# A single-core hybrid attention layer: the inverse turned on VectorE in blocks of 32, modulation in six pieces, new orders

## The chip, the core and the metric

The kernel runs on one core of one Trainium2 chip. TensorE (PE) multiplies matrices and writes its results into PSUM, which has eight banks; VectorE (DVE), ScalarE (ACT) and GpSimd (POOL) work on SBUF, and the first two read and write PSUM here too; SyncE (SP) issues nearly all DMA transfers. Each engine works through its own queue of instructions in order, and waits on semaphores that other engines raise. The metric is the time of one execution on the device in microseconds (us). The median of several runs counts. Beside it there is one execution recorded by the hardware profiler, from which every row below is taken.

## The reference

One layer on x with 256 tokens of 1024 channels, all float32. The condition c gives shift, scale and gate; the normalised and modulated tokens h go through one input projection of 4104 columns; eight heads of causal attention and four heads of a gated delta rule (chunks of 64 tokens) work on the results, and an output projection, a norm and the gate close the layer.

```
mod = silu(c) @ ada_w + ada_b
shift, scale, gate = split(mod, 3)
h = rmsnorm(x, pre_norm_w) * (1 + scale) + shift
mq, mk, mv, mg, dq, dk, dv, dz, db, da = split(h @ w_in)
o_moba = softmax(causal(rope(mq) @ rope(mk).T / 8)) @ mv * silu(mg)      # 8 heads of 64
dq, dk, dv = silu(short_conv([dq, dk, dv], conv_w))                      # 4 taps
g, beta = -exp(a_log) * softplus(da + dt_bias), sigmoid(db)
# per head (4 of 128) and chunk (4 of 64 tokens), G = cumsum(g):
A = (beta*k @ k.T) * strict_lower(exp(G_i - G_j))
u, w = inv(I + A) @ (beta*v), inv(I + A) @ (beta*k*exp(G))
v_new = u - w @ state;  o = (q*exp(G)) @ state + (q @ k.T * decay) @ v_new
state = state * exp(G_last) + (k*exp(G_last - G)).T @ v_new
y = [o_moba, rmsnorm(o_dn, dn_norm_w) * silu(dz)] @ w_out
out = x + gate * rmsnorm(y, post_norm_w)
```

(With one block of 256 tokens, the selection of blocks in the reference leaves the causal attention within this block.)

## The kernel before

The large products work on float32 data that is split in two parts, a rounded high part and the rest, and each product is made as three matmuls: high by high, high by low, low by high (lines 1366 to 1368). The weights come in 44 **units**. Units 0 to 15 are w_qkv, two for each of the eight blocks k of 128 channels, 128x768 each; units 16 to 35 are w_rest, ten groups of columns (mq, mk, mg, dz and others), two **halves** to a group, 128x1024 each; units 36 to 43 are w_out. A unit is loaded by SyncE into a raw buffer, ScalarE makes the high part (`hi(n)`, line 548), and GpSimd or VectorE the low part (`lo(n)`, line 473 on GpSimd, line 928 on VectorE; the tuple `DVE_LO` says which units are VectorE's). Four buffers hold the split parts: `hi(n)` waits until TensorE has used unit n - 4. Five buffers hold raw data (a few units have buffers of their own in tiles that are free early, hence the names qkvs, cv, rot and early in the rows).

**Modulation** comes before everything: h for block k needs the shift and scale of its 128 channels, that is a sum over all 1024 channels of c. It is worked out in pieces of one or two k, `PIECES` gives (first k, number). For the pieces below `ROWS` = 2, TensorE multiplies c with the rows of ada_w (`mod_rows`, line 1382), ScalarE copies the sums (`rows_copy`) and TensorE turns them into columns; for the others VectorE adds up rows times c (`mod_sums`, lines 945 to 949), eight operations of 256 columns for each k of the piece, and TensorE only adds up over the partitions (`mod`, line 1429: products of one column). Then VectorE forms scale and shift (`modulate`), ScalarE applies them (`modulated`) and makes the high part of h (`h_hi`), VectorE the low part (`h_lo`, line 918). `qkv_products(n)` waits for the low part of the piece in which its k lies, and for the low part of unit n. `busy(b, n)` issues n products of ones that only keep TensorE at work.

**The inverse** of I + A, for 16 matrices of 64x64 (4 heads by 4 chunks; they are handled as two halves of the tokens, t = 0 and 1), is built by doubling blocks: tt holds the transposed inverse of the diagonal blocks of 2^l, and level l joins pairs of blocks. A level is z = A by the odd blocks of tt (`z_products`, line 1591), a mask (`mask_z` on VectorE, line 1077), x = the turned tt by z (`x_products`, line 1614), and a subtraction into tt (`merge` on VectorE, line 1090). At level 0 z is A itself, turned by a product with the identity (line 1589). The turned tt, tile `ti`, is made at each level from 1 to 5 by products with the identity (`t_turn`, line 1603, tile cst holds it) and copied out of PSUM by ScalarE (`ti_copy`). `w_products` and `u_products` then use tt.

Around it stand the steps of the attention by pairs m of heads: `scores(m)` (line 1710), `maxima(m)` on VectorE, `probs(m)` (exp) on ScalarE, `normalise(m)` on VectorE (line 1136), `p_turn(m)` (line 1717), `pT_copy(m)` on ScalarE, `pv(m)` on TensorE. `gate_sums(i, k0, k1)` on VectorE sums the gate's columns (line 1161: rows of the gate's weights times c), i is the half of the weights; `load_gate(1)` waits until the first half is used. `heads_lo(m)` (line 1149) makes low parts of the attention's outputs, `y_products(k, t)` is the output projection.

The order on every engine is written out by hand, as a list of calls at the end of each engine's block. DMA issues go by the list on SyncE.

## Time and profile before

| | |
|---|---|
| Median of 3 runs | 197.25 us (197.16 to 197.33) |
| Profiled execution | 198.94 us |
| Span of its instructions | 197.2 us |
| Mean granted TensorE clock in it | 0.974 of full speed |
| Busy in it: TensorE, VectorE, ScalarE, GpSimd | 186.4, 133.6, 104.3, 87.8 us |
| Moved by DMA | 38.43 MB, mean 195 GB/s |

The span runs from the first to the last instruction; the time of the execution has 1.7 us more around it. PE stands for matmuls and PEld for the loading of their stationary operand, which overlaps them. A number as 1.00 or 0.50 in the column of the clock is the clock granted to TensorE as a share of 2.4 GHz. Times in the rows are us from the start of the span. A short matmul's own length in the rows is longer than its distance to the next one, as they overlap in the pipeline: the distance of starts is what one costs. A float32 product of small tiles stands in the trace with two records for each instruction.

### The profile page before, as it was taken

The page shows a single profiled execution, that of the slowest core. Times are in us where ns is not written, and L with a number is a line of the kernel's source. Part 1 is how long each engine was busy: PE and PEld are TensorE (multiplying, and loading weights), DVE is VectorE, ACT ScalarE, POOL GpSimd, SP SyncE. Part 2 cuts the span into 40 slices and gives each one's busy share as a digit, 9 for nine tenths or more (in the row PEclk, how much of TensorE's full clock was granted, in tenths as well). Part 3 has the DMA queues.
Part 4 walks back from the last instruction along what each step waited for, and adds up shares of the span by engine and source line. Part 5 has one row for each costly group of instructions (what it writes and reads, how often), then busy time and mean ns, then how long its engine had stood idle before and what let it go on. Part 6 is the DMA issues. An engine that isn't in the chain of part 4 may idle for free.

```text
span 197.2 us, 4749 instructions
## 1 busy us (share of the span) xinstructions
PE 186.4 (95%) x1912; PEld 170.3 (86%) x1912; DVE 133.6 (68%) x313; ACT 104.3 (53%) x202; POOL 87.8 (45%) x48
## 2 busy tenths in 40 slices
PE   7989979999999989999999999999999999999970
PEld 6777869999999989998998999899998997888850
DVE  0368687662049988997695368589986869769264
ACT  2653454455458689885611942302976648456230
POOL 2052559486997727869000670620519700440000
PEclk9999966999999999999999999999999999999996
DMA  6999999999200741503980076051950504920022
GB/s 179 400 393 406 402 406 403 400 403 408 118 2 13 228 188 14 202 0 83 423 345 12 0 218 214 3 213 22 394 228 6 212 3 135 416 90 0 0 108 106
DMA packets 11527, 38.43 MB, mean 195 GB/s; under 512 B 1393, under 2 KB 1521, under 8 KB 10994
## 3 DMA queue, kind: packets, MB, share of 16 engines
q1 hardware_dynamic: 11362, 37.61, 50.8%
q10 hardware_dynamic: 144, 0.52, 0.8%
q8 instruction: 15, 0.25, 0.5%
q14 instruction: 6, 0.05, 0.1%
HBM read 37.08 MB, written 1.05 MB: 193 GB/s over the span
## 4 chain that ended last, share of the span: by engine, by line
PE 79%; DVE 11%; DMA 3%; ACT 2%; issue 1%; POOL 1%; DVEq 0%; POOLq 0%; ACTq 0%
PE bank L1366 17%; PE bank L1367 16%; PE bank L1368 16%; DVE cv L971 6%; DMA ada<-in_ada 3%; PE bank L1377 3%; PE bank L1614 3%; PE bank L1603 3%; PE bank L1591 2%; PE bank L1382 2%; PE bank L1710 2%; PE bank L1717 1%; PE bank L1561 1%; PE bank L1726 1%; PE bank L1429 1%
## 5 line engine op out<-in xcount | busy, mean ns | idle before, releaser
L473 POOL TENSOR_TENSOR wlo<-raw,whi 128x1024 fp32r<-128x1024 f32 (+1 forms) x27 | 61.8, 2305 | 71.4 <-ACT whi L548 71.4
L1366 PE MATMUL bank<-hhi,whi 128*128 128x256 f32 x224 | 66.0, 295 | 1.6 <-DVE hlo L918 1.2
L1367 PE MATMUL bank<-hhi,wlo 128*128 128x256 f32 x224 | 64.5, 288 | 0.0
L1368 PE MATMUL bank<-hlo,whi 128*128 128x256 f32 x224 | 64.5, 288 | 0.0
L1366 PEld LDWEIGHTS bank<-hhi,whi 128*128 128x128 f32 x224 | 44.0, 196 | 2.9 <-DVE hlo L918 1.9
L1367 PEld LDWEIGHTS bank<-hhi,wlo 128*128 128x128 f32 x224 | 44.1, 197 | 0.0
L1368 PEld LDWEIGHTS bank<-hlo,whi 128*128 128x128 f32 x224 | 44.1, 197 | 0.0
L548 ACT ACTIVATE whi<-raw 128x1024 fp32r<-128x1024 f32 (+1 forms) x33 | 32.9, 1026 | 18.9 <-PE bank L1368 16.4
L971 DVE SCALAR_TENSOR_TENSOR cv<-bank,convh,cv 128x255 f32<-128x255 f32 (+2 forms) x36 | 17.0, 480 | 9.0 <-ACT cv L613 7.9
L947 DVE SCALAR_TENSOR_TENSOR bank<-ada,sml,bank 128x512 f32<-128x512 f32 x18 | 13.6, 754 | 1.4 <-DMA ada<-in_ada 0.9
L1366 PE MATMUL bank<-whi,ohi 128*128 128x512 f32 x32 | 12.6, 393 | 0.0
L1368 PE MATMUL bank<-wlo,ohi 128*128 128x512 f32 x32 | 12.5, 390 | 0.0
L1367 PE MATMUL bank<-whi,olo 128*128 128x512 f32 x32 | 12.5, 390 | 0.0
L1161 DVE SCALAR_TENSOR_TENSOR accg<-ada,sml,accg 128x512 f32<-128x512 f32 x16 | 12.0, 750 | 0.5
L1366 PE MATMUL bank<-whi,hhi 128*128 128x256 f32 x32 | 9.3, 291 | 0.0
L487 POOL TENSOR_TENSOR rot<-rot,cst 128x512 f32<-128x512 f32 x4 | 4.4, 1091 | 10.7 <-issue 6.8
L657 ACT ACTIVATE ti<-bank 128x256 f32<-128x256 f32 x10 | 3.9, 386 | 9.9 <-PE bank L1603 9.5
L1367 PE MATMUL bank<-whi,hlo 128*128 128x256 f32 x32 | 9.0, 283 | 0.0
L1368 PE MATMUL bank<-wlo,hhi 128*128 128x256 f32 x32 | 9.0, 282 | 0.0
L1377 PE MATMUL bank<-ones 128*128 128x256 f32 x24 | 8.0, 499 | 1.1 <-DVE ones L881 1.1
L473 POOL TENSOR_TENSOR wlo<-qkvs,whi 128x768 fp32r<-128x768 f32 x4 | 7.3, 1848 | 3.5 <-ACT whi L548 3.5
L1077 DVE TENSOR_TENSOR zt<-bank,cst 128x128 f32<-128x128 f32 x12 | 3.5, 288 | 6.9 <-PE bank L1591 6.7
(212 smaller groups left out, 352.3 us busy)
## 6 DMA issues: line engine op xcount, KB each, us to landing
raw<-in_w_rest SPq DMA_DIRECT2D x20, 512.0 KB, 5.4
ada<-in_ada SPq DMA_DIRECT2D x12, 512.0 KB, 10.0
ada<-in_gate_w SPq DMA_DIRECT2D x4, 1024.0 KB, 6.9
raw<-in_w_out SPq DMA_DIRECT2D x8, 512.0 KB, 5.0
ada<-in_ada SPq DMA_DIRECT2D x8, 256.0 KB, 7.2
raw<-in_w_qkv SPq DMA_DIRECT2D x5, 384.0 KB, 9.4
qkvs<-in_w_qkv SPq DMA_DIRECT2D x4, 384.0 KB, 10.9
cv<-in_w_qkv SPq DMA_DIRECT2D x4, 384.0 KB, 12.7
```

The source lines that it names most:

```text
L473: pool.tensor_tensor(split_u(wlo, n), raw_u(n), split_u(whi, n).bitcast(F32), ALU.subtract).then_inc(lo_done, 1)
L487: pool.tensor_tensor(rot[:, 1, :].rearrange("p (a s) -> p a s", a=2), rot[:, 0, :].rearrange("p (a s) -> p a s", a=2), cst[:, C_SIN:C_SIN ...
L548: act.activation(split_u(whi, n), raw_u(n), ACT.Copy).then_inc(hi_done, 1)
L947: link(dve.scalar_tensor_tensor(a, w, c_k, a, ALU.mult, ALU.add))
L971: ins = dve.scalar_tensor_tensor(cv[:, i, j:], b[:, 0:S - j], w, cv[:, i, j:], ALU.mult, ALU.add)
L1161: dve.scalar_tensor_tensor(a, adag[:, k, :], sml[:, 24 + k:25 + k], a, ALU.mult, ALU.add).then_inc(gate_acc, 1)
L1366: pe.matmul(out, a[0][ia], b[0][ib], start=start, stop=False, skip_group_check=skip)
L1367: pe.matmul(out, a[1][ia], b[0][ib], start=False, stop=False, skip_group_check=skip)
L1368: return pe.matmul(out, a[0][ia], b[1][ib], start=False, stop=stop, skip_group_check=skip)
L1377: pe.matmul(bank[b][:, 0:256], ones[:, :], ones[:, 0:1].to_broadcast([P, 256]), start=True, stop=True)
L1603: ins = pe.matmul(blocks(3 + 2 * t, 0, CHUNK)[r, h, :], tt[r, t * DH + h, :], ident_of(c), start=True, stop=True)
L1614: ins = pe.matmul(blocks(2 + 2 * t, 256, HALF)[r, h, :], ti[r, i, :], zt[r, i, :], start=True, stop=True)
```

## The change

- `PIECES` has six entries: (0, 1), (1, 1), (2, 1), (3, 1), (4, 2), (6, 2). The third and fourth are one k each. Each of the two has its own half of tile ada1.
- High and low parts of h are made one k at a time, and `hlo_done` counts k in place of pieces.
- The rows of piece 1 (`mod_rows(1, ...)`) stand before `qkv_products(0)` on TensorE, and their load before that of unit 1; `busy(1, 3)` becomes `busy(1, 2)`.
- `t_turn`, `ti_copy` and the product of A with the identity are gone. VectorE transposes in blocks of 32x32: am into ti for level 0, tt into ti for levels 1 to 5 (`turn`), which is enough as tt's blocks have at most 32 rows where ti is used. `first_pairs` makes the first level from ti.
- `DVE_LO` goes from (30, 32, 38, 41, 42, 43) to (21, 31, 33, 34, 36, 38, 41, 42, 43).
- The lists of all engines and of the loads are written in another order: among others half(11) and half(12) stand behind the u products, half(10) after z_products(1, 0), `gate_sums(1, 4, 8)` directly behind `gate_sums(1, 0, 4)`, `load_last` one place earlier, o_turn(1) before y_products(0, 1).

```diff
-PIECES = [(0, 1), (1, 1), (2, 2), (4, 2), (6, 2)]
+PIECES = [(0, 1), (1, 1), (2, 1), (3, 1), (4, 2), (6, 2)]
...
-        DVE_LO = (30, 32, 38, 41, 42, 43)
+        DVE_LO = (21, 31, 33, 34, 36, 38, 41, 42, 43)
...
             load_unit(0)
+            load_ada(1, 0, 2)
+            load_ada(1, 2, 4)
             load_unit(1)
             load_ada(2, 0, 2)
-            load_ada(1, 0, 2)
-            load_ada(1, 2, 4)
             load_unit(2)
...
                 act.wait_ge(h_done, k0 + n)
-                act.activation(hhi[:, k0:k0 + n, :], two(6 + p % 2)[:, 0:n, :], ACT.Copy).then_inc(hhi_done, 1)
+                for k in range(k0, k0 + n):
+                    act.activation(hhi[:, k, :], two(6 + p % 2)[:, k - k0, :], ACT.Copy).then_inc(hhi_done, 1)
...
-            def ti_copy(l, t):
-
-                act.wait_ge(turned, NT * (l - 1) + t + 1)
-                act.activation(heads(ti, t), blocks(3 + 2 * t, 0, CHUNK), ACT.Copy).then_inc(ti_done, 1)
...
+            def turn(l, t):
+
+                if l == 0:
+                    dve.wait_ge(a_done, 2 + 2 * t)
+                    link(dve.transpose(heads(ti, t), heads(am, t)))
+                else:
+                    dve.wait_ge(t_done, NT * (l - 1) + t + 1)
+                    dve.transpose(heads(ti, t), heads(tt, t)).then_inc(ti_done, 1)
+
+            def first_pairs(t):
+                dve.wait_ge(silu_done, 6)
+                dve.wait_ge(tt_init, 1)
+                link(dve.tensor_tensor(heads(zt, t), heads(ti, t).rearrange("p h (n two) -> p h n two", two=2)[:, :, :, 1],
+                                       cst[:, C_LV:C_LV + HALF].unsqueeze(1).to_broadcast([P, DH, HALF]), ALU.mult))
+                dve.tensor_tensor(heads_odd(tt, t, 0), heads_odd(tt, t, 0),
+                                  heads(zt, t).rearrange("p h (n b) -> p (h n) b", b=1), ALU.subtract).then_inc(t_done, 1)
...
-                pe.wait_ge(hlo_done, piece_of(k) + 1)
+                pe.wait_ge(hlo_done, k + 1)
...
-            busy(1, 3)
-            qkv_products(0)
+            busy(1, 2)
+            mod_rows(1, 0)
```

**The front, on TensorE.** Line 1382 of before is a row of `mod_rows` (line 1398 in the changed kernel), 1429 is `mod` (1445). Around the first product, before:

```order
L1408 MATMUL bank<-cst,sml 128x128 x2
L1377 MATMUL bank<-ones 128x256 x3
L1366 MATMUL bank<-hhi,whi 128x256
L1367 MATMUL bank<-hhi,wlo 128x256
L1368 MATMUL bank<-hlo,whi 128x256
```

and after:

```order
L1424 MATMUL bank<-cst,sml 128x128 x2
L1393 MATMUL bank<-ones 128x256 x2
L1398 MATMUL bank<-ada,sml 32x256 x8
L1382 MATMUL bank<-hhi,whi 128x256
L1383 MATMUL bank<-hhi,wlo 128x256
L1384 MATMUL bank<-hlo,whi 128x256
```

The eight rows of piece 1 stood behind the eighteen products of unit 0, and now stand ahead of them. The products of ones that follow the turn of piece 0 are two where they were three.

**One level of the inverse, on TensorE.** Line 1710 (1711 after) is `scores`; 1603 before is `t_turn`, 1591 before and 1603 after is z, 1614 is x. Before, from the turned A on:

```order
L1589 MATMUL bank<-cst,am 64x64 x16
L1710 MATMUL bank<-kT,qT 128x128 x2
L1710 MATMUL bank<-kT,qT 128x256 x2
L1603 MATMUL bank<-cst,tt 64x64 x16
L1591 MATMUL bank<-tt,am 64x32 x16
L1614 MATMUL bank<-zt,ti 64x32 x16
```

and after, from the z of level 1, second half of the tokens, to the x of level 2:

```order
L1603 MATMUL bank<-tt,am 64x32 x8
L1614 MATMUL bank<-zt,ti 64x32 x16
L1603 MATMUL bank<-tt,am 64x32 x16
L1614 MATMUL bank<-zt,ti 64x32 x16
```

Nothing stands between the x of one level and the z of the next any more. The products of h by unit 26 (half(10)), which stood between the turn and the z of level 2, stand ahead of the first row shown.

**The same levels, on VectorE.** Before, two levels (1077 is `mask_z`, 1090 `merge`; the reciprocal and the two products behind it are `normalise(1)`):

```order
L1077 TENSOR_TENSOR zt<-bank,cst 128x128 x2
L1090 TENSOR_TENSOR tt<-tt,bank 128x32x4 x2
L1132 RECIPROCAL bank<-stat 128x4
L1136 TENSOR_TENSOR pr<-pr,bank 128x2x128
L1136 TENSOR_TENSOR pr<-pr,bank 128x2x256
L1077 TENSOR_TENSOR zt<-bank,cst 128x128 x2
L1090 TENSOR_TENSOR tt<-tt,bank 128x16x8 x2
```

and after (1066 is the transpose, 1079 `mask_z`, 1086 `merge`, 1057 `q_decayed(1)`):

```order
L1079 TENSOR_TENSOR zt<-bank,cst 128x128
L1066 STREAM_TRANSPOSE ti<-tt 128x256 x2
L1079 TENSOR_TENSOR zt<-bank,cst 128x128
L1086 TENSOR_TENSOR tt<-tt,bank 128x64x2 x2
L1066 STREAM_TRANSPOSE ti<-tt 128x256
L1079 TENSOR_TENSOR zt<-bank,cst 128x128
L1066 STREAM_TRANSPOSE ti<-tt 128x256
L1079 TENSOR_TENSOR zt<-bank,cst 128x128
L1057 TENSOR_TENSOR qd<-qd,qkvs 128x512
```

Each level has gained two transposes, between the masks. The scaling of q by its decay stood behind the merges of level 3.

**The late part, on VectorE.** Before, from the third group of maxima on (928 a low part, 1149 `heads_lo`, 1132 and 1136 `normalise(2)`, 1161 the gate's sums, 1181 `state_update`, 1113 `gate`):

```order
L1126 SCALAR_TENSOR_TENSOR stat<-stat,ones 128x4
L928 TENSOR_TENSOR wlo<-raw,whi 128x1024
L1149 TENSOR_TENSOR olo<-stg,ohi 128x256
L1132 RECIPROCAL bank<-stat 128x4
L1136 TENSOR_TENSOR pr<-pr,bank 128x2x128
L1136 TENSOR_TENSOR pr<-pr,bank 128x2x256
L1161 SCALAR_TENSOR_TENSOR accg<-ada,sml,accg 128x512 x4
L1181 COPY state<-bank 128x256 x2
L1113 SCALAR_TENSOR_TENSOR gm<-th,bank 128x512
```

and after (1122, 1157, 1177, 915, 1128, 1132, 1109 in the same roles):

```order
L1122 SCALAR_TENSOR_TENSOR stat<-stat,ones 128x4
L1157 SCALAR_TENSOR_TENSOR accg<-ada,sml,accg 128x512 x4
L1177 COPY state<-bank 128x256 x2
L915 TENSOR_TENSOR wlo<-raw,whi 128x1024
L1128 RECIPROCAL bank<-stat 128x4
L1132 TENSOR_TENSOR pr<-pr,bank 128x2x128
L1132 TENSOR_TENSOR pr<-pr,bank 128x2x256
L915 TENSOR_TENSOR wlo<-raw,whi 128x1024
L1157 SCALAR_TENSOR_TENSOR accg<-ada,sml,accg 128x512 x8
L915 TENSOR_TENSOR wlo<-raw,whi 128x1024
L1109 SCALAR_TENSOR_TENSOR gm<-th,bank 128x512
```

Three low parts stand where one stood, eight sums of the gate follow `normalise(2)` in place of four, and four more have come in right behind the maxima. `heads_lo(0)` stands ahead of this stretch.

## Rows read from the trace of the kernel before

**Rows 1.** The page: busy time by engine; the chain that ended last

```profile
PE 186.4 (95%) x1912; PEld 170.3 (86%) x1912; DVE 133.6 (68%) x313; ACT 104.3 (53%) x202; POOL 87.8 (45%) x48
...
PE 79%; DVE 11%; DMA 3%; ACT 2%; issue 1%; POOL 1%; DVEq 0%; POOLq 0%; ACTq 0%
```

**Rows 2.** Stretches: from:to, length, busy by engine (x), PEclk, DMA share, GB/s

```profile
26.40:33.10 6.70, 5.97 (x29) 5.68 (x28) 5.26 (x10) 3.84 (x6) 4.11 (x3) 0.50 1.03 408
36.20:44.90 8.70, 8.70 (x74) 8.70 (x74) 5.54 (x10) 4.96 (x8) 5.70 (x4) 1.00 1.03 400
136.50:155.90 19.40, 19.21 (x173) 18.19 (x172) 16.73 (x37) 13.61 (x35) 10.78 (x5) 1.00 0.56 218
160.00:170.00 10.00, 10.00 (x113) 8.30 (x114) 9.50 (x19) 6.60 (x14) 0.00 (x0) 1.00 0.49 167
```

**Rows 3.** Timeline, TensorE, front: start, length, line, tiles, x, [idle before <-releaser]

```profile
13.82 0.39 PE L1366 MATMUL bank<-hhi,whi 128*128 128x256 f32 x1 [0.44 <-DVE hlo L918]
...
23.75 1.05 PE L1429 MATMUL bank<-ones,acc 128*128 128x1 f32 x8 [0.35 <-DVE acc L949]
...
25.24 0.35 PE L1366 MATMUL bank<-hhi,whi 128*128 128x256 f32 x1 [0.43 <-POOL wlo L473]
...
36.19 0.36 PE L1366 MATMUL bank<-hhi,whi 128*128 128x256 f32 x1
...
44.91 0.95 PE L1429 MATMUL bank<-ones,acc 128*128 128x1 f32 x8
```

**Rows 4.** Timeline, TensorE, first levels of the inverse

```profile
102.58 1.15 PE L1589 MATMUL bank<-cst,am 64*64 64x64 f32 x32
103.65 0.93 PE L1710 MATMUL bank<-kT,qT 64*128 64x128 f32 x8
104.51 1.15 PE L1603 MATMUL bank<-cst,tt 64*64 64x64 f32 x32
105.49 1.07 PE L1591 MATMUL bank<-tt,am 64*64 64x32 f32 x32
106.56 1.12 PE L1614 MATMUL bank<-zt,ti 64*64 64x32 f32 x32
```

**Rows 5.** Groups by line: engine, tiles, xcount, busy us, mean ns, idle before

```profile
L473 POOL TENSOR_TENSOR wlo<-raw,whi 128x1024 fp32r<-128x1024 f32 (+1 forms) x27 | 61.8, 2305 | 71.4 <-ACT whi L548 71.4
...
L928 DVE TENSOR_TENSOR wlo<-raw,whi 128x1024 fp32r<-128x1024 f32 x6 | 7.3, 1221 | 0.5 <-ACT whi L548 0.3
...
L1077 DVE TENSOR_TENSOR zt<-bank,cst 128x128 f32<-128x128 f32 x12 | 3.5, 288 | 6.9 <-PE bank L1591 6.7
...
L1101 DVE STREAM_SHUFFLE rot<-bank 128x512 f32<-128x512 f32 x4 | 3.0, 740 | 0.0
```

**Rows 6.** Timeline, all engines, where unit 7 lands

```profile
32.38 0.85 ACT L548 ACTIVATE whi<-qkvs 128x768 fp32r<-128x768 f32 x1 [2.51 <-DMA qkvs<-in_w_qkv]
...
32.50 0.75 DVE L949 SCALAR_TENSOR_TENSOR acc<-ada,sml,bank 128x512 f32<-128x512 f32 x1
...
33.30 1.86 POOL L473 TENSOR_TENSOR wlo<-qkvs,whi 128x768 fp32r<-128x768 f32 x1 [0.48 <-ACT whi L548]
```

**Rows 7.** Timeline, late part, VectorE, GpSimd and TensorE

```profile
130.35 6.32 DVE L1161 SCALAR_TENSOR_TENSOR accg<-ada,sml,accg 128x512 f32<-128x512 f32 x8
...
131.64 1.90 PE L1624 MATMUL bank<-tt,kw 64*128 64x64 f32 x32
...
138.88 2.67 POOL L473 TENSOR_TENSOR wlo<-raw,whi 128x1024 fp32r<-128x1024 f32 x1 [9.58 <-ACT whi L548]
...
139.20 2.64 DVE L1149 TENSOR_TENSOR olo<-stg,ohi 128x256 fp32r<-128x256 f32 x1
...
154.85 1.02 DVE L1136 TENSOR_TENSOR pr<-pr,bank 128x256 f32<-128x256 f32 x2
...
159.23 0.82 PE L1717 MATMUL bank<-cst,pr 128*128 128x128 f32 x6
...
163.69 0.42 DVE L1149 TENSOR_TENSOR olo<-stg,ohi 128x256 fp32r<-128x256 f32 x1
```

More of the change, by code:

```diff
@@ L1280, in _ @@
             gate(0)
+            k_tokens(0)
             row_sum(0)
             maxima(0)
+            k_tokens(1)
             row_sum(1)
             normalise(0)
-            k_tokens(0)
-            k_tokens(1)
-            v_tokens(0)
             decayed(0)
+            turn(0, 0)
+            first_pairs(0)
+            q_decayed(0)
             decayed(1)
             gated_heads(0)
-            v_tokens(1)
-            mask_z(0, 0)
-            mask_z(0, 1)
+            v_tokens(0)
+            turn(0, 1)
+            maxima(1)
+            first_pairs(1)
             mask_z(1, 0)
+            turn(1, 0)
+            turn(1, 1)
             mask_z(1, 1)
@@ L1297, in _ @@
             merge(1, 1)
-            maxima(1)
+            turn(2, 0)
             mask_z(2, 0)
+            turn(2, 1)
             mask_z(2, 1)
+            q_decayed(1)
             merge(2, 0)
@@ L1354, in _ @@
             dn_lo(0)
+            dn_lo(1)
             lo(41)
@@ L1814, in _ @@
             qkv_products(9)
-            mod(4)
+            mod(5)
             qkv_products(10)
@@ L1855, in _ @@
             x_products(1, 1)
-            t_turn(2, 0)
-            t_turn(2, 1)
-            half(10)
             z_products(2, 0)
@@ L1888, in _ @@
             u_products(0)
+            half(11)
+            half(12)
+            state_products(0)
+            scores(2)
             half(13)
             half(14)
+            half(16)
+            vnew_products(1)
+            p_turn(2)
             half(15)
-            state_products(0)
-            p_turn(2)
-            half(16)
+            half(17)
             pv(2)
-            vnew_products(1)
+            qk_products(0)
+            u_products(1)
+            state_products(1)
             scores(3)
-            state_products(1)
-            half(17)
             half(18)
```

334 lines of the change are left out of this document (151 added, 183 removed).

## The prediction, made before the changed kernel was timed

> **What bounds the kernel now.** I read the page first: TensorE is busy 95% of the span, and four fifths of the chain that ended last is its own [rows 1]. The stretches say where the rest lies [rows 2]: from 36 us on TensorE has work all the time, so what leaves its queue there shortens the kernel, unless a wait takes its place. Only the front is different. There TensorE waits for h (0.35 us idle before eight tiny products at 23.75, 0.43 before the product at 25.24, which waits for a low part), and from 26.4 to 33.1 the granted clock is 0.50, the 1.2 GHz level, at which 29 matmuls end where 36.2 to 44.9 holds 74 [rows 2, 3]. The fall came right behind the thin stretch of 23.2 to 25.2. A unit of w_qkv (18 matmuls) takes (44.91 - 36.19) / 4 = 2.18 us at full clock, and the four between the two groups of mod products are 6 to 9, so unit 7 starts at 36.19 + 2.18 = 38.37 [rows 3].
>
> The profiled execution took 198.94 us for a span of 197.2, the median of the three runs is 197.25. The sum below is of time in the span; I take it off the median, since the 1.7 us between are outside the instructions.
>
> **Part 1, TensorE's turns go.** Six groups of 16 products with the identity (32 records each) leave its queue: the one that turned A (start 102.58, next at 103.65: 1.07 us) and five that turned T (104.51 to 105.49: 0.98 us each) [rows 4]. That is 1.07 + 5 x 0.98 = **6.0 us** off the path, in a stretch without idle time. ScalarE loses ten copies and GpSimd three low parts; both have idle time, so that is worth nothing by itself.
>
> VectorE gets 12 transposes of 128x256. No row shows one. From below the bound is an operation on 128 columns, 0.287 us; from above a shuffle of 512 columns out of PSUM, 0.740 us [rows 5]. I take 0.4 us, nearer to the first, as the size lies between and the source is SBUF. The page "VectorE: DVE Perf Modes" of the Trainium skill, section "The three transpose paths", gives 311 ns for a 128x128 bf16 transpose on VectorE; no run here shows that, and by it the sum would be some 0.3 us better.
>
> What takes their place? A level of the inverse now is z (1.07), mask, x (1.05), merge, for both halves of the tokens [rows 4], 2.1 us on TensorE. On VectorE it is 2 masks and 2 merges of 0.29 and 2 transposes of 0.4: 2.0 us [rows 5]. For one half the chain is half of z 0.53, 0.1 to hand over, mask 0.29, half of x 0.53, 0.1, merge 0.29, 0.1: 2.0 us, and the masks queue behind the transposes. So both engines and the chain need about the same, and before the turns filled what was over. Two of five levels have other products between. I take 0.2 us of waiting for each of four levels, 0.8 us, and 0.1 for the start. With transposes of 0.29 it is 0.3, with 0.74 a level needs 2.6 us on VectorE and it is 3.
>
> **Part 2, the second piece ahead of the first product, six pieces.** Bytes decide here, at 400 GB/s all through the front [rows 2]. The rows of piece 1 land earlier, since its load passes unit 1 and half of piece 2: by 0.39 + 1.05 MB, 3.6 us at that rate. The first product (13.82) starts 0.3 us later, behind those rows; then mod(1) is at hand at once, and pieces 2 and 3 are summed apart, with 256 columns at a time. Against 23.75 for mod(2) of before this lets TensorE reach unit 7 some 3 us sooner [rows 3]. There it stops: unit 7 and both halves of the piece for k = 4, 5 stand behind the same bytes as before. Unit 7 landed at 32.4, its low part started at 33.30 and takes 1.8; the sum for k = 4, 5 ended at 33.25 [rows 6]. Unit 7 can start at 33.30 + 1.85 = 35.15 at the earliest, against 38.37: 3.2 us ahead. Between the end of unit 6 (about 14.1 + 7 x 2.18 + 3 us for mods and small waits, 32.5) and 35.15 TensorE has only mod(4). The pieces behind (ScalarE now splits k by k, units 9 and 10 land at 36 and 40 by their bytes) leave **2.5 us** of it by unit 10.
>
> But that is a thin stretch of 2.6 us, more than the one of 23.2 to 25.2 behind which the clock fell. If it falls again, at 33 to 37, for the 6.8 us that it did, TensorE works at 0.2135 us a matmul in place of 0.119 (29 against 74 in those stretches, less the waits) and loses up to 3.0 us, now with no slack but the wait for unit 7's low part. Then 0.2 to 1.4 us of the gain are left; I take **0.7**.
>
> **Part 3, more on VectorE late.** Three more low parts (1.22 us, DVE_LO from six to nine; four of them stand where one stood), and the second half of the gate's sums moves ahead of the last softmax. Before it was 27.6 us from the end of scores(2) at 131.64 to the turn of the last probabilities at 159.23; the w products (1.90) and the first u now come ahead of scores(2), the second u and a qk group come in: 25.5 to 25.9 us with the same seven halves [rows 7]. VectorE was busy 16.73 us from the second last maxima to the end of the last normalise [rows 2]. In this stretch of its queue it now has three low parts (3.7) and eight gate sums (6.32 by the row at 130.35) more, and a gate's product, and one operation of 2.64 that was long by a wait (below) has left it: 16.7 + 3.7 + 6.3 + 0.7 - 2.6 = 24.8 us [rows 5, 7], plus the wait for the second gate weights (they can only be asked for when the first are used; 0 to 1 us) and what GpSimd holds up. Before, normalise ended at 155.9 and its product started at 159.23: 3.4 us of slack [rows 7]. That slack is used up, and I put the wait at 0 to 2.5 us, **1.1**.
>
> What holds VectorE up by GpSimd: olo<-stg,ohi, both inputs in SBUF, took 2.64 us at 139.20, beside a GpSimd operation that ran from 138.88 to 141.55, and 0.42 at 163.69 with GpSimd idle [rows 7]. The Trainium skill, page "SBUF — State Buffer", section "Who interferes with whom", has the rule: a VectorE instruction with two SBUF inputs and a GpSimd instruction that reads SBUF exclude each other, the second one waits the first out. The trace agrees, 2.2 us of waiting in that row. It speaks against this change: first_pairs takes its z from ti and not from PSUM, so it becomes such an instruction, and low parts 27 to 30 are now made by GpSimd (2.3 us each [rows 5]) while VectorE inverts. By ScalarE's order low part 28 starts after probs(1), so that only q_decayed(1) meets it: I count 0.4 us of it within the 0.9 above, as far as small products cover it.
>
> Everything else is reordering of products with the same durations. The tail, from y(0,0) on, has the same products and I count it as nothing. load_last is moved ahead of nothing that it waits for; it stands behind units 41 and 40, thus behind low part 36 on VectorE, at about 153, and lands by 160, when gate_rows(0) wants it. Cover for that: 0 to 1 us.
>
> **Sum.** 6.0 + 0.7 - 0.9 - 1.1 = 4.7 us: 197.25 - 4.7 = 192.5 us.
>
> **Rivals.**
> (a) *The clock holds, or falls so early (by 23 us) that the wait for unit 7 absorbs it.* Then 2.5 us stay of the front: 192.5 - 1.8 = 190.7. For it: fewer long waits up to 31 us than before. Against: 2.6 us of nearly nothing at 32.5.
> (b) *The removed work was filler.* The inverse becomes bound by the round trip through VectorE, with transposes at 0.74: 3.0 in place of 0.9 us, and 2.2 in place of 1.1 late: 192.5 + 3.2 = 195.7. For it: VectorE is already busy 9.50 of 10 us from 160 to 170 [rows 2]. Against: it waits between masks in the inverse.
> (c) *Slower: the transposes themselves exclude GpSimd.* GpSimd has four low parts (4 x 2.3 = 9.2 us) in and around the inverse. Should each hold a transpose or first pair for most of its length, 7 to 9 us are added to the chain where TensorE has nothing else: 192.5 + 8 - 0.9 = 199.6. The point is 4.7 us, or two and a half operations waited out. Against: GpSimd made low parts during the inverse before too, and the mean of the twelve masks is still 0.288 [rows 5], though a mask reads PSUM on one side.
> (d) *The change doesn't do what it says in front*: TensorE reaches unit 7 no sooner than before. 0 in place of 0.7, 193.2; inside the forecast's own range.
>
> **Chances.** The forecast with (d) 0.50, its own range 191.3 to 194.3; (a) 0.26; (b) 0.16; (c) 0.08. The range 189.8 to 195.6 leaves out (c), the half of (b), and a little of (a). A measurement of this kernel can tell 0.2%, 0.4 us. Faster by more: 0.89; within: 0.03 (only between (b) and (c)); slower: 0.08.
>
> **What would show it.** In the profile after: 192 matmul records fewer and none between cst and tt; z to z of neighbouring levels 2.1 to 2.5 us; transposes near 0.4 us, and none over 1 (else (c)); idle TensorE before about 33 and 35 us, a second stretch at clock 0.5 that starts by 37 (absent: (a)); normalise ending about when its product starts. The forecast is wrong if TensorE waits more than 4 us in all behind 45 us, or if unit 7's products start later than 36 us.

## The result, and the profile after

The changed kernel takes 195.1 us (median of 4 executions, 194.84 to 195.14), the kernel before 197.29 us (4 executions, 197.16 to 197.47). The ratio is 0.9886, with a 95% interval of 0.9869 to 0.9903: 2.2 us faster, where 4.7 had been forecast. The time lies inside the wide range of 189.8 to 195.6 us and above the forecast's own, 191.3 to 194.3. All medians, here and below, are of fast executions alone: one that takes over 1.5% more than the fastest of its kernel counts as slow and is left out.

The first look is at the page after, its busy times and its chain:

```profile
PE 181.3 (94%) x1718; PEld 164.7 (85%) x1718; DVE 141.9 (74%) x341; ACT 102.2 (53%) x195; POOL 81.7 (42%) x45
...
PE 66%; DVE 16%; DMA 7%; ACT 4%; issue 2%; SPq 2%; POOL 2%; DVEq 0%; POOLq 0%; ACTq 0%
```

Against [rows 1] TensorE has lost 5.1 us of work and 194 records; 192 of them are the turns. VectorE has gained 8.3 us. The chain is no longer four fifths TensorE: VectorE holds 16% of it in place of 11%, and DMA 7% in place of 3%.

Next are spans and granted clocks. The first line is of the changed kernel, the second of the kernel before in another execution (run as an experiment, below, under the name before_again):

```profile
core 0: 193.0 us, clock 0.976
```

```profile
core 0: 195.5 us, clock 0.997
```

The execution of before from which the prediction was made had a span of 197.2 us at a mean clock of 0.974. That was not its usual execution. A reader who subtracts the two profiled spans finds 4.2 us; between usual executions it is 2.5.

Where these 2.5 us lie is seen from four places in TensorE's timeline: the first product of ba, the first of scores(0), the first of the output projection, and the end of the span. The columns are start, length, line, tiles. Before_again:

```profile
57.16 0.28 PE L1466 MATMUL bank<-hhi,wbs 128*16 128x256 f32 x1
...
86.62 0.93 PE L1710 MATMUL bank<-kT,qT 64*128 64x128 f32 x8
...
163.14 0.40 PE L1366 MATMUL bank<-whi,ohi 128*128 128x512 f32 x1
```

and the changed kernel:

```profile
57.63 0.28 PE L1482 MATMUL bank<-hhi,wbs 128*16 128x256 f32 x1
...
89.09 0.93 PE L1711 MATMUL bank<-kT,qT 64*128 64x128 f32 x8
...
160.68 0.39 PE L1382 MATMUL bank<-whi,ohi 128*128 128x512 f32 x1
```

| Stretch | before_again | after | difference | forecast |
|---|---|---|---|---|
| start to ba (front) | 57.16 | 57.63 | +0.5 | -0.7 |
| ba to scores(0) (middle) | 29.46 | 31.46 | +2.0 | 0 |
| scores(0) to y(0, 0) (inverse and late part) | 76.52 | 71.59 | -4.9 | -4.0 |
| y(0, 0) to the end | 32.4 | 32.3 | 0.0 | 0 |

The part that the prediction was mostly about did better than forecast. The front gave nothing, and the middle, which it never priced, lost two fifths of what the inverse won. (Both columns are of one execution each.)

### The profile page after: what moved, and what is told of

Its sections match the earlier page's. It is cut to its first block, busy times and chain, and to the rows that moved or that the text cites. A ratio compares the mean times of both kernels' runs of the same rounds, so it can differ in the third digit from the quotient of the medians.

```text
span 193.0 us, 4376 instructions
## 1 busy us (share of the span) xinstructions
PE 181.3 (94%) x1718; PEld 164.7 (85%) x1718; DVE 141.9 (74%) x341; ACT 102.2 (53%) x195; POOL 81.7 (42%) x45
## 4 chain that ended last, share of the span: by engine, by line
PE 66%; DVE 16%; DMA 7%; ACT 4%; issue 2%; SPq 2%; POOL 2%; DVEq 0%; POOLq 0%; ACTq 0%
PE bank L1382 14%; PE bank L1383 13%; PE bank L1384 13%; DVE cv L958 9%; DMA qkvs<-in_w_qkv 7%; PE bank L1393 4%; PE bank L1603 3%; PE bank L1614 3%; PE bank L1398 2%; SPq L351 2%; DVE wlo L915 2%; PE bank L1718 2%; PE bank L1727 1%; PE bank L1711 1%; DVE ssq L1010 1%
## 5 line engine op out<-in xcount | busy, mean ns | idle before, releaser
L475 POOL TENSOR_TENSOR wlo<-raw,whi 128x1024 fp32r<-128x1024 f32 (+1 forms) x24 | 55.5, 2321 | 70.7 <-ACT whi L547 70.7
L547 ACT ACTIVATE whi<-raw 128x1024 fp32r<-128x1024 f32 (+1 forms) x33 | 33.5, 1027 | 21.9 <-PE bank L1384 10.9
L915 DVE TENSOR_TENSOR wlo<-raw,whi 128x1024 fp32r<-128x1024 f32 x9 | 14.0, 1566 | 2.0 <-ACT whi L547 2.0
L934 DVE SCALAR_TENSOR_TENSOR bank<-ada,sml,bank 128x256 f32<-128x256 f32 (+1 forms) x24 | 14.9, 620 | 0.7
L676 ACT ACTIVATE pr<-bank,stat 128x128 f32<-128x128 f32 (+1 forms) x16 | 6.5, 422 | 6.0 <-DVE stat L1122 6.0
```

The lines of the kernel that those rows point to most:

```text
L475: pool.tensor_tensor(split_u(wlo, n), raw_u(n), split_u(whi, n).bitcast(F32), ALU.subtract).then_inc(lo_done, 1)
L547: act.activation(split_u(whi, n), raw_u(n), ACT.Copy).then_inc(hi_done, 1)
L676: act.activation(pr[:, e, o:o + w], bank[ATT[e]][:, o:o + w], ACT.Exp, scale=AD ** -0.5, bias=stat[:, 16 + i:17 + i], accum_out=stat[:, 32 ...
L915: dve.tensor_tensor(split_u(wlo, n), raw_u(n), split_u(whi, n).bitcast(F32), ALU.subtract).then_inc(dve_lo_done, 1)
L934: link(dve.scalar_tensor_tensor(a, w, c_k, a, ALU.mult, ALU.add))
```

## Experiments

### The kernel before once more: which execution was profiled?

No edit.

> The kernel before, unchanged, to see how its executions differ. Theory A: the profiled execution of before (span 197.2, mean clock 0.974, own time 198.94) was one in which the clock fell at 26 to 33 us, and most executions are not such: they take 197.2 to 197.4 with a span of about 195.2 and a mean clock near 0.99, so that the change gained only 2.2 us and not the 4.2 us by which the two profiled spans differ. Theory B: the clock falls in every execution of before, the spans are 197.2 with clock 0.974, and the 1.7 us stand outside of the span in the profiled one alone.

The 12 executions of this run and the 29 of before beside it have the same two kinds. In 33 of the 41 the mean clock is 0.983 or more, and the span 195.2 to 196.0. In the other 8 the mean clock is 0.973 to 0.976, and the span 197.3 to 197.9 (one 199.9). The stretch of the low clock of [rows 2], in the usual execution:

```profile
23.00:25.20 2.20, 1.46 (x12) 1.16 (x10) 1.20 (x2) 1.06 (x2) 1.90 (x2) 1.00 1.03 406
26.40:33.10 6.70, 5.07 (x43) 4.87 (x42) 5.26 (x10) 3.82 (x6) 4.16 (x3) 1.00 1.03 409
```

PEclk, the third number from the end, is 1.00 where [rows 2] had 0.50, behind a thin stretch that was just as thin. Units 6 to 9, ba and all behind them stand 1.7 us earlier (ba at 57.16; in the execution profiled first it stood at 58.84). The other seven of the 8 are put to the same fall by their mean clock and span only, as no trace of them was kept. Theory A holds. The 1.7 us between 198.94 and 197.25 were not only something outside the span: the profiled execution was an unusual one. Every execution of before has 1.7 to 1.9 us outside its span (197.26 against 195.5 here), and the changed kernel 2.0 (195.06 against 193.0), which takes another 0.3 from the gain.

### The front alone, the inverse alone

Front_only is the kernel before with six pieces, h split k by k, the rows of piece 1 ahead of the first product, and the loads and ScalarE's order up to unit 16 as changed. Inv_only is the kernel before with the inverse on VectorE and nothing else:

```diff
-            z_products(0, 0)
-            z_products(0, 1)
...
-            t_turn(1, 0)
-            t_turn(1, 1)
...
             decayed(0)
+            turn(0, 0)
+            first_pairs(0)
             decayed(1)
             gated_heads(0)
+            turn(0, 1)
+            first_pairs(1)
             v_tokens(1)
```

> Before with only the six pieces, the rows of piece 1 ahead of the first product, and the order of loads and of ScalarE up to unit 16. Theory A (where the clock does not fall in before, the landing of unit 7 and the loads set the front either way): 197.0 to 197.6, no gain. Rival (2.5 us come of it wherever the clock does not fall): 194.8 to 195.5.

> Before with only the inverse on VectorE (turns and first pairs), all else as before. Theory A (the turns were on the path, what the whole change lost it lost elsewhere): 6.0 us leave TensorE, 0.5 to 1.5 of waiting come in its place: 192 to 193 us. Rival (the turns were filler; VectorE's round trip is the bound): over 195.

Front_only: 197.41 us, ratio 0.9988 (0.9949 to 1.0027), no gain. (Its profiled execution, 198.6 us, is one of the four of twelve that took over 198; in it the clock is 0.51 from 35.4 to 41.8.) Inv_only: 201.8 us, ratio 1.0164 (1.0095 to 1.0233). The edit that was to bring 6 us alone makes the kernel **slower**, by 4.3 us between the medians and by 1.9 to 4.6 by the interval. The time lies in the rival's range, but neither theory had a loss of this size or its cause, so the timeline had to say why. All engines, where the second half of the tokens enters the inverse (1061 is the transpose of am, 1069 and 1071 are the two operations of first_pairs, 473 a low part on GpSimd, 1593 z):

```profile
100.80 0.29 DVE L1069 TENSOR_TENSOR zt<-ti,cst 128x128 f32<-128x128 f32 x1
101.13 0.29 DVE L1071 TENSOR_TENSOR tt<-tt,zt 128x128 f32<-128x128 f32 x1
...
102.34 0.43 DVE L1061 STREAM_TRANSPOSE ti<-am 128x256 f32<-128x256 f32 x1
...
102.72 7.07 POOL L473 TENSOR_TENSOR wlo<-raw,whi 128x1024 fp32r<-128x1024 f32 x3 [11.00 <-ACT whi L548]
102.81 2.42 DVE L1069 TENSOR_TENSOR zt<-ti,cst 128x128 f32<-128x128 f32 x1
...
105.26 2.31 DVE L1071 TENSOR_TENSOR tt<-tt,zt 128x128 f32<-128x128 f32 x1
...
107.62 1.07 PE L1593 MATMUL bank<-tt,am 64*64 64x32 f32 x16 [3.55 <-DVE tt L1071]
```

First_pairs(0), with GpSimd idle, takes 0.29 + 0.29. First_pairs(1) begins 0.1 us behind the start of three low parts in a row, and takes 2.42 + 2.31: each of its operations waits until a low part has ended. TensorE waits 3.55 us for it. Then comes this (a stretch in the form of [rows 2]):

```profile
108.00:115.80 7.80, 7.63 (x70) 7.46 (x68) 3.60 (x17) 1.72 (x8) 1.78 (x1) 0.50 0.62 203
```

The clock falls in the wait, at 106, and stands at 0.50 until 116; 70 records end in the 7.8 us shown. The collision costs 4.2 us on VectorE. What the clock costs is an estimate: 7.8 us at half of it are at most 3.9 us of TensorE's work.

Waits alone don't bring a fall, though. The same execution goes on with waits of 0.50, 0.48 and 0.58 us among the small products, and keeps the full clock:

```profile
117.00:134.00 17.00, 15.44 (x296) 14.35 (x292) 13.85 (x39) 2.28 (x4) 4.54 (x3) 1.00 0.11 36
```

```profile
129.22 1.18 PE L1604 MATMUL bank<-zt,ti 64*64 64x32 f32 x32 [0.58 <-DVE zt L1077]
```

The collision is the exclusion of [rows 7], on an operation that the change has created. The transposes are not subject to it: in the changed kernel GpSimd makes low parts without a pause from 113.47 to 120.47, in the middle of the inverse, and six of the ten transposes of tt stand in that stretch. The transposes in the changed kernel (columns as in [rows 5]):

```profile
L1066 DVE STREAM_TRANSPOSE ti<-tt 128x256 f32<-128x256 f32 x10 | 4.1, 428 | 0.0
```

and its timeline, GpSimd and VectorE:

```profile
113.47 7.00 POOL L475 TENSOR_TENSOR wlo<-raw,whi 128x1024 fp32r<-128x1024 f32 x3 [7.32 <-ACT whi L547]
...
114.23 0.42 DVE L1066 STREAM_TRANSPOSE ti<-tt 128x256 f32<-128x256 f32 x1
...
115.84 0.44 DVE L1066 STREAM_TRANSPOSE ti<-tt 128x256 f32<-128x256 f32 x1
```

### The inverse alone, kept clear of GpSimd

```diff
+            def after_pairs():
+
+                pool.wait_ge(t_done, 2)
...
+            after_pairs()
             lo(27)
```

> Before with only the inverse on VectorE, as inv_only, but GpSimd starts low part 27 only when both first pairs are done. In inv_only the two operations of the second first pair took 2.42 and 2.31 us beside GpSimd's low parts where 0.29 is their length alone, TensorE stood idle, and the clock fell behind that. Theory A (this collision is what made inv_only slower): the 4.2 us and the fall go, 192.5 to 194.5. Rival (VectorE's round trip bounds the inverse in any case): above 196.

198.14 us (196.31 to 198.99), ratio 1.002 (0.9989 to 1.005). Some 3.5 of the 4.3 us are back: first_pairs(1) takes 0.29 + 0.29, and z starts at 103.59 in place of a stop until 107.62. The gain that theory A wanted on top isn't there. The time is in the rival's range, above 196, but its cause, a round trip that bounds every level, is not what the trace shows: TensorE is idle in four places. The longest is before scores(1), for gated_heads(0), which now stands on VectorE behind the first transpose and first_pairs(0). The next, 0.37 us, is before x of level 1, and two are further on (1706 is scores(1), 1144 gated_heads(0), 1135 normalise(1), 1713 p_turn(1), 1060 q_decayed(0), 1082 the mask, 1609 x):

```profile
102.74 0.93 PE L1706 MATMUL bank<-kT,qT 64*128 64x128 f32 x8 [1.55 <-DVE stg L1144]
...
111.90 1.02 DVE L1135 TENSOR_TENSOR pr<-pr,bank 128x256 f32<-128x256 f32 x2
...
112.98 0.87 PE L1713 MATMUL bank<-cst,pr 128*128 128x128 f32 x6 [0.50 <-DVE pr L1135]
...
115.16 0.68 DVE L1060 TENSOR_TENSOR qd<-qd,qkvs 128x512 f32<-128x512 f32 x1
...
116.42 0.77 PE L1609 MATMUL bank<-zt,ti 64*64 64x32 f32 x18 [0.48 <-DVE zt L1082]
```

and two stretches:

```profile
103.60:117.00 13.40, 12.06 (x274) 11.34 (x272) 10.44 (x37) 5.12 (x13) 7.05 (x3) 1.00 0.49 159
117.50:122.00 4.50, 4.50 (x28) 4.41 (x24) 3.74 (x9) 0.00 (x0) 1.09 (x1) 0.62 0.00 0
```

Together 2.9 us of waits; 0.50 and 0.48 of them stand behind VectorE work that isn't the inverse's. The clock then falls to 0.62 in the mean of 117.5 to 122. So an inverse on VectorE in the old order of the rest is worth nothing by the median. This profile is of the fastest of eleven executions: it gains 1.3 us from scores(0) to y(0, 0) (75.21 us, against 76.52), and what the longer ones lost in place of that no trace shows. The changed kernel has no such wait, and its whole inverse has the full clock; the next two runs look into that:

```profile
109.80:120.50 10.70, 10.70 (x282) 9.83 (x278) 8.77 (x29) 4.13 (x6) 7.00 (x3) 1.00 0.48 150
```

### How much VectorE has left in a level, and what order does

In turns_twice every transpose of tt is made twice:

```diff
-                    dve.transpose(heads(ti, t), heads(tt, t)).then_inc(ti_done, 1)
+                    link(dve.transpose(heads(ti, t), heads(tt, t)))
+                    dve.transpose(heads(ti, t), heads(tt, t)).then_inc(ti_done, 1)
```

> The changed kernel with each of the ten transposes of tt made twice (10 x 0.43 us of work more on VectorE, and a hand-over each). It shows how much VectorE has left over in the inverse, where a level takes 2.1 us on TensorE without waiting. Theory A (VectorE has 0.4 to 0.6 us left per level, so that about half of the 0.85 more per level comes through): 2 to 3.5 us more, 197 to 198.6. Rival (the transposes of the second half are hidden): under 1 us more, up to 196.

In qd_back q_decayed(0) and q_decayed(1) go to their old places:

```diff
             first_pairs(0)
-            q_decayed(0)
...
             mask_z(2, 1)
-            q_decayed(1)
...
             merge(3, 1)
+            q_decayed(0)
...
             merge(4, 0)
+            q_decayed(1)
             merge(4, 1)
```

> The changed kernel with q_decayed(0) and q_decayed(1) on VectorE at their old places, behind the merges of level 3 and between those of level 4. In inv_gap the x products of level 4 waited 0.55 us behind q_decayed(0). Theory A (the order on VectorE within the levels is what lets the turns go without a wait): 0.5 to 0.7 us more, 195.5 to 195.9, and 197 to 199 in executions where the clock falls behind it. Rival (VectorE has room for it anywhere): 194.9 to 195.3.

Turns_twice takes 206.0 us, ratio 1.0451 (1.0393 to 1.051): 11 us for 4.3 us of work. Its waits are small (0.21 us before an x of level 1, 0.35 before each x of level 2, and no other over 0.1 in the levels); then the clock falls, and it is 0.50 from 114.4 to 134.5:

```profile
104.00:109.00 5.00, 4.98 (x70) 4.43 (x67) 4.59 (x19) 1.72 (x8) 2.10 (x1) 1.00 0.39 119
...
110.00:133.00 23.00, 22.30 (x331) 20.16 (x329) 17.13 (x47) 5.62 (x11) 8.13 (x4) 0.59 0.22 73
```

Theory A expected waits of 2 to 3.5 us. The waits are 0.9 us, and the price is in the clock behind them: 23 us at a mean of 0.59.

Qd_back adds no work at all. One execution took 195.91 us with a mean clock of 0.986. The other four took 199.79, 201.87, 204.04 and 205.02 us, with clocks from 0.966 down to 0.933; they lie 2 to 4.7% above the first, so there is no ratio for this kernel, and what they lost can't be put down to the edit. One of these four (1057 is q_decayed, 1614 x, 1603 z):

```profile
117.09 0.68 DVE L1057 TENSOR_TENSOR qd<-qd,qkvs 128x512 f32<-128x512 f32 x1
...
118.36 1.18 PE L1614 MATMUL bank<-zt,ti 64*64 64x32 f32 x32 [0.48 <-DVE zt L1079]
...
119.27 1.27 DVE L1057 TENSOR_TENSOR qd<-qd,qkvs 128x512 f32<-128x512 f32 x1
...
120.79 1.07 PE L1603 MATMUL bank<-tt,am 64*64 64x32 f32 x16 [0.73 <-DVE tt L1086]
```

and its stretches:

```profile
109.00:118.00 9.00, 8.88 (x224) 8.12 (x222) 6.78 (x23) 3.91 (x10) 3.21 (x2) 1.00 0.44 169
119.20:131.00 11.80, 11.07 (x133) 9.69 (x130) 8.41 (x19) 2.94 (x7) 4.22 (x3) 0.55 0.23 77
```

The wait before x of level 4 is 0.48 us, as in inv_gap. From 119.2 to 131 the mean clock is 0.55. (The second q_decayed is 1.27 us long here, as it ran into low parts that GpSimd made from 114.80 to 119.99; z waits 0.73 us behind it.) The execution of 195.91 is 0.8 us over the changed kernel, at the edge of theory A's first case; the others took 4 to 9 us more than that, beyond the 197 to 199 of its second. So a price of 0.8 us for the old places rests on one execution.

That the waits bring the fall is not shown. In turns_twice, inv_gap and qd_back waits of 0.35 to 0.73 us came before it, and the changed kernel has neither. But inv_only had three waits of 0.48 to 0.58 us among the same products at the full clock, and lo21_pool (below) 2.04 and 0.95 us just ahead of the inverse. What all four have in common is that TensorE waited somewhere in the inverse; what decides whether and for how long the clock falls stays open.

### What TensorE's turns cost there

In turns_on_pe TensorE turns tt at the levels 1 to 5 again, between z and x, besides VectorE; the result isn't used:

```diff
+            t_fill(1, 0)
+            t_fill(1, 1)
             x_products(1, 0)
             x_products(1, 1)
```

> The changed kernel with TensorE's turns of tt put in again for levels 1 to 5, beside VectorE's, between z and x; their result isn't used. It measures the term of 5 x 0.98 us. Theory A (TensorE is the bound in the levels of the changed kernel, no wait is there to fill): 4.7 to 5.0 us more, 199.8 to 200.1. Rival (the turns fill waiting): 197 to 198.5.

199.81 us, ratio 1.0103 (1.007 to 1.0136), against 195.09 of the changed kernel beside it: 4.7 us, as forecast for TensorE as the bound. The removed turns were on the path, at some 0.9 us each. (In the profiled execution, at 200.42 us, scores(0) to y(0, 0) is 75.97 us, 4.4 more than in the changed kernel; another 1.0 lies behind y(0, 0), with a wait of 0.94 us for VectorE.)

### The middle: low part 21 and the order around it

The 2.0 us of the middle had no term in the prediction. VectorE and GpSimd in the changed kernel, where unit 21's low part stands (915; 475 are GpSimd's low parts, 1101 the last step of rope(1), 1010 the sums of squares, behind which the second convolutions and the columns for scores and inverse come):

```profile
76.18 0.69 DVE L1101 TENSOR_TENSOR kT<-rot 128x512 f32<-128x512 f32 x1 [0.76 <-POOL rot L489]
...
76.44 2.69 POOL L475 TENSOR_TENSOR wlo<-raw,whi 128x1024 fp32r<-128x1024 f32 x1 [0.36 <-ACT whi L547]
...
76.79 3.41 DVE L915 TENSOR_TENSOR wlo<-raw,whi 128x1024 fp32r<-128x1024 f32 x1
...
79.34 3.13 POOL L475 TENSOR_TENSOR wlo<-raw,whi 128x1024 fp32r<-128x1024 f32 x1 [0.21 <-ACT whi L547]
```

A low part is 1.22 us on VectorE [rows 5]. This one is 3.41: it waited for GpSimd's low part that started 0.35 us before it, and the next on GpSimd (3.13) then waited for the end of this one. It ends at 80.20, and TensorE needs it for unit 21's products at 80.2. The trace of turns_twice shows what that costs. Up to the inverse this is the changed kernel, and its execution has no second fall of the clock (1.00 in the stretch in which the changed kernel's profile has 0.54, shown below):

```profile
76.74 3.41 DVE L915 TENSOR_TENSOR wlo<-raw,whi 128x1024 fp32r<-128x1024 f32 x1
...
80.21 0.39 PE L1383 MATMUL bank<-hhi,whi 128*128 128x256 f32 x1 [1.74 <-DVE wlo L915]
```

TensorE waits 1.74 us for this one low part. That is most of the 2.0 us: ba to scores(0) is 31.44 us there and 31.46 in the changed kernel's profile, where the low clock stretches TensorE's work and no wait is left to be seen.

The first attempt gave it back to GpSimd, where it stood before:

```diff
-        DVE_LO = (21, 31, 33, 34, 36, 38, 41, 42, 43)
+        DVE_LO = (31, 33, 34, 36, 38, 41, 42, 43)
...
             rope_sin(0)
+            lo(21)
             rope_sin(1)
```

> The changed kernel with the low part of unit 21 back on GpSimd. In the changed kernel it took 3.41 us on VectorE, ahead of the second group of convolutions, from which TensorE's second group of scores and all of the delta rule wait. Theory A: the low part costs 0.9 us on the path: 194.0 to 194.4. Rival: the products wait for other things there, 195.0 to 195.3.

It takes 196.9 us (195.7 to 198.04), ratio 0.9948 (0.9905 to 0.999), in place of 194.2: 1.8 us slower than the changed kernel. Where it looked, the theory held: ba to scores(0) is 30.21 us, 1.3 less. But scores(0) to y(0, 0) is 74.48 in place of 71.59, and the rest 1.0 longer, since the collision only moved: rope_sin(1) on GpSimd now stands behind low part 21, VectorE waits 3.62 us for it, and then its last step of rope(1) takes 2.80 in place of 0.69. TensorE waits 2.04 us for the columns behind scores(0), and 0.95 behind that. So the place among the others decides what such an operation costs. Two more runs put the old order of the middle back, one on VectorE and GpSimd alone, one on ScalarE (softplus ahead of conv_tanh(2), taps and norms) and TensorE (k_turn(0) ahead of cum) too:

```diff
             conv_silu(3)
             cum_copy()
-            rope(1)
-            lo(21)
             sum_squares(0)
             sum_squares(1)
+            rope(1)
             sum_squares(2)
-            sum_squares(3)
             conv(4)
+            sum_squares(3)
             conv(5)
```

> As mid_all, but only VectorE's and GpSimd's order is as before; ScalarE's (softplus behind conv_tanh(2), taps later) and cum ahead of k_turn(0) stay changed. Theory A (it is VectorE's chain of rope(1), low part 21 and the sums that is late): 193.0 to 193.9. Rival (it is cum, for which TensorE waited 1.43 us in the changed kernel and 1.14 in the one before, and k_turn(0) behind it): 194.2 to 194.8.

> The changed kernel with the order of the middle stretch (57 to 89 us) as before on VectorE, GpSimd, ScalarE and TensorE: rope(1) behind two sums of squares, low part 21 on GpSimd, softplus ahead of conv_tanh(2), k_turn(0) ahead of cum. From ba to scores(0) the changed kernel took 31.45 us, the kernel before 29.46. Theory A (the middle's order lost 2.0 us, and front, inverse and late part are independent of it): 192.8 to 193.6. Rival (the 2 us are the price of the later loads and high parts, which this kernel keeps): 194.7 to 195.3.

Mid_vector: 198.39 us, ratio 1.0062 (1.0025 to 1.0099). Mid_all: 194.16 us, ratio 0.9831 (0.9786 to 0.9876). The order on VectorE is the same in both, yet they are 4.2 us apart. In mid_vector ScalarE's squares come later (VectorE waits 2.78 us for them before 76.66, and 1.39 in mid_all), and this sets rope(1) beside a low part:

```profile
79.80 5.17 POOL L475 TENSOR_TENSOR wlo<-raw,whi 128x1024 fp32r<-128x1024 f32 x2
...
79.94 2.77 DVE L1102 TENSOR_TENSOR kT<-rot 128x512 f32<-128x512 f32 x1 [0.76 <-POOL rot L489]
...
82.77 0.39 PE L1382 MATMUL bank<-whi,hhi 128*128 128x256 f32 x1 [1.58 <-DVE kT L1102]
```

1102 is the step that takes 0.69 alone, and TensorE waits 1.58 us for it. The columns' last step starts at 91.16 in place of 86.50, and TensorE waits another 1.73 us for them and 0.95 behind that. In mid_all step 1102 stands at 78.24, ahead of the low parts that start at 78.88, and takes 0.69; ba to scores(0) is 30.17 us there (57.16 to 87.33), 1.3 less than in the changed kernel, and most of what is left over before is a wait of 0.89 us for a low part of GpSimd at 81.42. The expectation for mid_vector, 193.0 to 193.9, was wrong by 4.5 us: the last step of rope(1) starts 1.7 us later and takes 2.1 us more. Mid_all fits neither of its own: it regains about half of the 2.0 us, where theory A had all of it (192.8 to 193.6) and the rival nothing. Its profile is of the fastest of five executions, at 193.13 us.

Last, the changed kernel and mid_all side by side:

> The changed kernel, unchanged, in the same call as the next three. Theory A (its second clock fall, behind the wait for cum at 72 us, costs it nothing, since VectorE's chain is late there by more): spans of 192.8 to 193.2 with mean clocks of 0.976 and of 0.994 alike, median 194.9 to 195.2. Rival: the executions with the higher clock are shorter by 1.5 us.

> mid_all once more, beside the changed kernel. Theory A (the middle's order costs the changed kernel what its VectorE chain is late, and the fall of the clock now decides the rest): 193.1 to 195.0 with a median of about 194.1, 0.9 us less than the changed kernel; executions without a second fall near 193. Rival: no difference that can be told, 194.8 to 195.2.

After_again 195.09 us, ratio 0.9884 (0.9854 to 0.9914); mid_all_again 194.16 us, ratio 0.9836 (0.9803 to 0.9869). The medians are 0.9 us apart, and both repeat what these kernels took before, though the intervals overlap: most likely the version with the old middle is the better one of the two. The changed kernel's executions with a mean clock of 0.993 and 0.995 took 195.12 and 194.82, those with 0.974 took 194.78 and 195.06 (two with 0.968 and 0.973 took 195.85 and 196.18): its second fall, from 74.3 on,

```profile
74.30:77.60 3.30, 3.30 (x19) 3.30 (x18) 2.54 (x4) 3.30 (x6) 2.25 (x2) 0.54 1.00 421
```

costs it nothing that can be told, as theory A had it. The reason is the low part of unit 21: with the fall TensorE comes to it as it ends, without the fall it waits 1.74 us for it (turns_twice, above), and reaches scores(0) at the same time, 89.09 and 89.03.

## Why the prediction was wrong, step by step

Two steps failed. The larger is the sentence "Everything else is reordering of products with the same durations": it put the middle at nothing, and the runs show 2.0 us there. The other is the front's +0.7, set against an unusual execution; the runs show -0.5, and 0.0 by the median of front_only.

- **The baseline.** It took the median of before as the time of the profiled execution less what lies outside the instructions. The clock's fall at 26.4, on which part 2 rests, belonged to that execution and not to the median (8 of 41 executions are of this kind). The sentence "I take it off the median" mixed the two. The profiled time was 1.7 us over the median; that row should have been asked what is different in this execution.
- **Part 2, the front, -0.7.** The mechanism is right in nearly every row. TensorE reaches unit 7 at 35.73, forecast 35.15 at the earliest and, by the sign of being wrong, 36 at the latest, and waits before it for the sum of k = 4, 5 and the low part, 1.35 and 0.82 us. The clock then falls, as forecast "at 33 to 37":

```profile
33.85 1.05 PE L1445 MATMUL bank<-ones,acc 128*128 128x1 f32 x8 [1.35 <-DVE acc L936]
35.73 0.36 PE L1382 MATMUL bank<-hhi,whi 128*128 128x256 f32 x1 [0.82 <-POOL wlo L475]
```

and its stretches:

```profile
37.00:38.00 1.00, 1.00 (x7) 1.00 (x6) 0.65 (x1) 0.97 (x4) 0.38 (x1) 0.51 1.01 394
...
39.00:40.00 1.00, 1.00 (x6) 1.00 (x6) 0.96 (x2) 0.00 (x0) 1.00 (x1) 0.50 1.04 402
40.00:42.00 2.00, 2.00 (x17) 2.00 (x17) 1.79 (x3) 1.70 (x2) 1.57 (x2) 0.89 1.05 409
```

  All ten profiles taken of kernels with the new front show one between 33 and 44 us. But it was compared with a before that had fallen too. In before_again unit 6 starts here:

```profile
34.49 0.36 PE L1366 MATMUL bank<-hhi,whi 128*128 128x256 f32 x1
```

  Unit 7 is then at 34.49 + 2.18 = 36.67, not at 38.37: the new front is 0.9 us ahead of it, not 3.2. The 54 matmuls from 35.73 on take 8.1 us where 6.5 is their time at full clock, and 1.6 us lost against 0.9 won is the +0.5 of the table within 0.2. (The prediction's 0.2135 and 0.119 us a matmul are 0.206 and 0.118 by the busy times of [rows 2]; that changes its 3.0 us by 0.1.) Whether a front without the fall would shorten the kernel stays open: the executions of the changed kernel with a mean clock of 0.993 and 0.995 leave hardly any room for a fall and are no shorter, and there is no trace of them. Rival (d), no gain in front, is what came, for another reason.
- **Part 1, the turns, -6.0 + 0.9.** The term was right to some 0.2 us: turns_on_pe measures 4.7 for the five (4.9 forecast). The transposes take 0.428 us, forecast 0.4, bounds 0.287 and 0.740. The Trainium skill, "VectorE: DVE Perf Modes", section "The three transpose paths", gives 311 ns for a 128x128 bf16 tile; no run here has that shape. The waits of 0.9 didn't come: no wait over 0.2 us stands in TensorE's timeline from 89 to 160. They are real, though, in the old order of the rest (inv_gap, 0.5 each in the levels). In the changed kernel v_turn(1) stands on TensorE behind the x of level 2, and q_decayed on VectorE ahead of level 1 and of the merges of level 2; that this is what keeps the waits away is argued, and qd_back bears it out in one execution. Rival (b), "the removed work was filler", is refuted for the changed kernel; the inverse alone brought nothing, with 2.9 us of waits in its trace.
- **Part 3, the late part, +1.1.** VectorE's 24.8 us of work were 23.6, in a stretch of 25.2 (131.07 to 156.26), and TensorE's 25.5 to 25.9 were 25.8 (130.95 to 156.78). The last product found its input ready 0.5 us before. The sizes were right to about 1 us, and the wait of 1.1 was added without a need: of VectorE's operations there none was held up by GpSimd, which was busy 9.8 us in 40 (120 to 160), and the wait for the second gate weights was 0.6.

```profile
155.24 1.02 DVE L1132 TENSOR_TENSOR pr<-pr,bank 128x256 f32<-128x256 f32 x2
...
156.78 0.82 PE L1718 MATMUL bank<-cst,pr 128*128 128x128 f32 x6
```

- **Rival (c), transposes excluded by GpSimd.** Refuted for transposes, true for first pairs. The prediction named the latter as a case of the rule and priced it at 0.4, since by ScalarE's order the two would not meet. In the changed kernel they don't (0.291 and 0.292 us in the mean); one step to the side, in inv_only, it costs 4.2 us, and a fall of the clock stands behind it. By the Trainium skill, "SBUF — State Buffer", section "Who interferes with whom", a VectorE instruction contends with GpSimd's reads of SBUF when it has two inputs there, and, outside VectorE's two-port modes, not when it has at most one. The rows shown here agree: those with two (first pairs, the last step of rope, the low part of unit 21) were held up, by 2.0 to 2.2 us each, and a q_decayed that started late in GpSimd's work by 0.6; transposes and masks with at most one were not.
- **The middle, +2.0, missing.** The prediction had put all new low parts of VectorE into "late", and "everything else is reordering of products with the same durations". But low part 21 stands at 76.79, and TensorE needs it for the next products: without a fall of the clock it waits 1.74 us for it (turns_twice), and with the low part back on GpSimd ba to scores(0) is 1.3 us shorter (lo21_pool). The prediction's own row of an excluded operation, 2.2 us of waiting, is what it was held up by, had it been applied here. Neither sign of being wrong came: TensorE's waits behind 45 us are 1.4 us in all, since the low clock from 74.3 on filled the time in which it would have waited. Together: 1.2 us of the front and its baseline, 2.0 of the middle, 0.3 outside of the span, less the 0.9 by which inverse and late part did better, make 2.6 us, and the forecast was off by 2.5.

The share of the gain that the inverse brought, 4.9 us of 76.5, is 1.1 less than the 6.0 us removed. No single wait makes it up (TensorE is idle 0.3 us there), and no run here shows where it lies.

## What to carry to other kernels

Before a profile is taken as the time of a kernel, its own time has to be set against the median, and a difference of 0.8% explained; here it was a fall of the clock that most executions don't have. The same holds for the traces of experiments: those of inv_gap, mid_all and turns_twice are of the fastest execution of their kernel. When work moves to VectorE, list each of its instructions with two inputs in SBUF and what GpSimd does at that moment: the same operation took 0.29 or 2.4 us, and a shift of less than 2 us elsewhere decided which. A wait can also hide in a low clock: TensorE looked busy where it would have waited 1.74 us. And an edit's worth depends on the order around it: the inverse on VectorE was worth nothing or less with the order unchanged, and 4.9 us with the new one.

## What the runs showed of the hardware

- In four kernels (inv_only, inv_gap, turns_twice, qd_back) TensorE waited 0.35 to 3.6 us in the inverse, and behind that 4.5 to 23 us ran at a mean clock of 0.50 to 0.62. The changed kernel, without such waits, has 1.00 there. It isn't a rule: inv_only kept 1.00 from 117 to 134 with waits of 0.50, 0.48 and 0.58 us, and one execution of qd_back had a mean clock of 0.986 over its whole span.
- In the changed kernel, 3.3 us at a mean clock of 0.54 changed nothing in when scores(0) starts (89.09, against 89.03 in turns_twice at the full clock), since TensorE had a wait of 1.74 us in front of it.
- Two operations on VectorE of 0.29 us each, one behind the other, each waited out a whole low part of GpSimd (2.42 and 2.31 us): GpSimd, with the next of three queued, got its turn between them. In the other direction GpSimd's low part took 3.13 where 2.4 is usual, behind VectorE's.
- A transpose in blocks of 32x32 of 128x256 float32 in SBUF takes 0.43 us on VectorE, beside GpSimd or not.
